# Two transformer blocks on eight cores: a second attention whose three engines each follow an order of their own

### Which function is being tuned?

```
proj = rms_norm(x, norm_mix_pre) @ w_in
q, k, v, cb, cc, cx, g_att, g_conv = split(proj)     # q, k, v, cb, cc, cx: 512 wide; gates: 1024
z    = q @ k.T / sqrt(64)                             # per head, 8 heads
log_keep = where(s < t, log_sigmoid(-z), 0)
later    = reversed_cumsum(log_keep) - log_keep
w    = where(s < t, exp(log_sigmoid(z) + later), 0)   # stick-breaking weights
y_att  = (w @ v) @ w_att_branch
y_conv = (cb * causal_dwconv(cc * cx, conv_mix_w)) @ w_conv_branch
merged = sigmoid(g_att) * y_att + sigmoid(g_conv) * y_conv
x = x + rms_norm(merged @ w_out, norm_mix_post)
```

### What does the change do?

`PLAN` becomes three lists, one for TensorE, one for ScalarE, one for VectorE. The chain of a head is cut into steps of its own: `p`, `e`, `l`, `w` on ScalarE; `m`, `u`, `c`, `d` on VectorE. The mask matmuls are gone: `m` is an add on VectorE, in place in PSUM, ahead of `p`. Two copies that rounded the mask and the identity, on ScalarE, are gone too, and the mask is loaded straight into place. Scores take the odd banks first and wait for the attended head (`at_out`), which holds an even bank, only ahead of their second half. Units stand in another order: one convolution unit ahead of the first scores, more between the pairs, nine gates and inputs after `s6`. Four convolution branch tiles (`b0` to `b3`) move ahead of or around `y8`, with their banks exchanged with the attention branch's, and two of the `br` chunks are loaded earlier, between the units' tiles.

The diff, cut:

```diff
-PLAN = """
-s6 s7 cc2 cx2 cb2 cc3 cx3 cb3 t6 ga0 a6 gc0 t7 ga1 a7
+PE_PLAN = """
+s6 ga1 ga2 cb2 gc1 ga4 gc3 gc5 gc4 ga3 t6 cx3 a6 t7
+s8 cb3 ga5 gc6 a7 gc2 ga7 ga6 t8 b0 a8 b1 b2 y8 b3
+ACT_PLAN = """
+p0 e0 cc1 p1 l0 e1 l1 k1.0 w0 k1.1 t0 w1 a0 t1 a1
+DVE_PLAN = """
+m0 m1 cx0 u0 c0 k1.0 d0 u1 c1 k1.1 t0 d1 cb0 t1 cx1
...
         def conv_bank(f):
-            return PB[:, (0, 1, 6, 7)[f % 4], 0:QN]
+            return PB[:, (2, 3, 6, 7)[f % 4], 0:QN]
         def att_bank(f):
-            return PB[:, 2 + f % 4, 0:QN]
+            return PB[:, (0, 1, 4, 5)[f % 4], 0:QN]
...
+            for n in range(EARLY_SLOTS, O_BR):
+                if n == O_BR - 6:
                     sp.wait_ge(S["un_mm"], UNIT_OF["k", 3, 1] + 1)
+                    own_weights(sp, O_BR)
+                elif n == O_BR - 4:
+                    own_weights(sp, O_BR + 1)
+                own_weights(sp, n)
...
             def stick_scores(i):
                 if i:
-                    pe.wait_ge(S["z_e"], min(i, HEADS - 1))
-                    pe.wait_ge(S["at_out"], min(i, HEADS - 1))
+                    pe.wait_ge(S["z_e"], i)
...
-                for b in range(2):
+                for b in (1, 0):
                     cols = slice(FW * b, FW * b + FW)
+                    if b == 0 and i:
+                        pe.wait_ge(S["at_out"], i)
                     for q, k, x in ((QHI, KHI, 0), (QHI, KLO, 1), (QLO, KHI, 2)):
                         for h, row in zip(heads, rows):
-                            pe.matmul(PB[:, 2 * (h % 2) + b, :], q[row, f, LOOK:QN], k[row, f, cols], start=x == 0, stop=False)
-                for h in heads:
-                    for b in range(2):
-                        ins = pe.matmul(PB[:, 2 * (h % 2) + b, :], IDR[:, :], MASK[:, FW * b:FW * b + FW], start=False, stop=True)
-                    ins.then_inc(S["z_mm"], 1)
+                            ins = pe.matmul(PB[:, 2 * (h % 2) + b, :], q[row, f, LOOK:QN], k[row, f, cols],
+                                            start=x == 0, stop=x == 2)
+                            if b == 0 and x == 2:
+                                ins.then_inc(S["z_mm"], 1)
...
+                elif kind == "b":
+                    if i == 0:
+                        pe.wait_ge(S["un_v"], evacuated(UNIT_OF["cb", 3, 0])[1])
+                        pe.wait_ge(S["at_out"], HEADS)
+                    elif i == 2:
+                        for u in (len(UNITS) - 2, len(UNITS) - 1):
+                            sem, value = evacuated(u)
+                            pe.wait_ge(S[sem], value)
+                    branch(i, 0)
...
-                if f + 1 < KT:
+                if 4 <= f + 1 < KT:
                     branch(f + 1, 0)
                 branch(f, 1)
...
+            def masked(i):
+                z = pair(i % 2)[0:stick_rows(i), :]
+                if i == 0:
+                    v.wait_ge(S["mask_in"], 16)
+                elif i == HEADS:
+                    v.wait_ge(S["mask_before_in"], 16)
+                v.wait_ge(S["z_mm"], i + 1)
+                v.tensor_tensor(z, z, MASK[:, :] if i < HEADS else MASKH[:, :], ALU.add).then_inc(S["z_masked"], 1)
```

More of the change, by code:

```diff
@@ L105 @@
 STICK_STEPS = HEADS + 1
-PLAN = """
[L111 to L114, removed]
-s6 s7 cc2 cx2 cb2 cc3 cx3 cb3 t6 ga0 a6 gc0 t7 ga1 a7
-s8 gc1 ga2 gc2 ga3 gc3 ga4 gc4 t8 ga5 gc5 ga6 a8 gc6 ga7 gc7 y8
-""".split()
+PE_PLAN = """
+q0 q1 q2 q3 x k0.0 k0.1 cc0
+s0 cx0 cc1 k1.0 k1.1 t0 cb0 a0 t1 cx1 a1
+s2 k2.0 cc3 cc2 k2.1 t2 cb1 a2 t3 a3
+s4 cx2 k3.0 k3.1 t4 gc0 ga0 a4 t5 gc7 a5
+s6 ga1 ga2 cb2 gc1 ga4 gc3 gc5 gc4 ga3 t6 cx3 a6 t7
+s8 cb3 ga5 gc6 a7 gc2 ga7 ga6 t8 b0 a8 b1 b2 y8 b3
+"""
+ACT_PLAN = """
+q0 q1 q2 q3 x k0.0 k0.1 cc0
+p0 e0 cc1 p1 l0 e1 l1 k1.0 w0 k1.1 t0 w1 a0 t1 a1
+p2 e2 p3 l2 k2.0 e3 cc3 l3 cc2 w2 k2.1 t2 w3 a2 t3 a3
+p4 e4 p5 l4 e5 l5 k3.0 w4 k3.1 t4 gc0 w5 ga0 a4 t5 gc7 a5
+p6 ga1 p7 ga2 e6 e7 l6 gc1 l7 ga4 gc3 gc5 w6 gc4 ga3 t6 w7 a6 t7
+p8 e8 ga5 l8 gc6 a7 gc2 w8 ga7 ga6 t8 y8
+"""
+DVE_PLAN = """
+q0 q1 q2 q3 k0.0 k0.1
+m0 m1 cx0 u0 c0 k1.0 d0 u1 c1 k1.1 t0 d1 cb0 t1 cx1
+m2 m3 u2 k2.0 c2 u3 d2 c3 d3 k2.1 t2 cb1 t3
+m4 m5 cx2 u4 c4 k3.0 d4 u5 c5 k3.1 t4 d5 t5
+m6 m7 cb2 u6 c6 u7 d6 c7 d7 t6 cx3 t7
+m8 cb3 u8 c8 d8 h8
+"""
 KINDS = ("q", "k", "cc", "cx", "cb", "ga", "gc")
@@ L124, in parsed @@
     return kind, int(rest[0] or 0), int(rest[1]) if len(rest) > 1 else 0
-PLAN = [parsed(step) for step in PLAN]
-UNITS = [step for step in PLAN if step[0] in KINDS]
+PE_PLAN, ACT_PLAN, DVE_PLAN = ([parsed(step) for step in plan.split()] for plan in (PE_PLAN, ACT_PLAN, DVE_PLAN))
+UNITS = [step for step in PE_PLAN if step[0] in KINDS]
 UNIT_OF = {step: u for u, step in enumerate(UNITS)}
-PLACE_OF = {step: place for place, step in enumerate(PLAN)}
 BY_VECTOR = ("q", "k", "cx", "cb")
[L133 to L137, removed]
+BY_BOTH = ("q", "k")
+assert [step for step in ACT_PLAN if step[0] in KINDS] == [s for s in UNITS if s[0] in BY_BOTH or s[0] not in BY_VECTOR]
+assert [step for step in DVE_PLAN if step[0] in KINDS] == [s for s in UNITS if s[0] in BY_VECTOR]
 def evacuated(u):
@@ L1103, in stick_scores_before @@
                 pe.wait_ge(S["qh_set"], 1 + 4 * 4)
-                banks = [(PB[0:HROWS, b, :], slice(FW * b, FW * b + FW)) for b in range(2)]
-                for dst, cols in banks:
+                for b in range(2):
+                    dst, cols = PB[0:HROWS, b, :], slice(FW * b, FW * b + FW)
                     for f in range(4):
@@ L1744, in attended_before @@
                                ACT.Copy).then_inc(S["at_out"], 1)
-            for place, (kind, i, h) in enumerate(PLAN):
-                if kind == "s":
-                    soft_part(i)
+            for kind, i, h in ACT_PLAN:
+                if kind == "p":
+                    absolute(i)
+                elif kind == "e":
+                    exp_of(i)
+                elif kind == "l":
+                    log_of(i)
+                elif kind == "w":
+                    weights(i)
                 elif kind == "t":
@@ L1757, in _ @@
                     act.activation(X1T[:, :, LOOK:QN], pair_tiles(0), ACT.Copy).then_inc(S["own_set"], 1)
[L1758 removed]
                 else:
                     unit(kind, i, h)
[L1761 to L1764 removed]
+            act.wait_ge(S["un_a"], sum(kind not in BY_VECTOR for kind, _, _ in UNITS))
             for f in range(2):
```

138 lines of the change are left out of this document (64 added, 74 removed).

### What did one profiled run look like?

The page is one execution under the profiler, slowest core; times in us unless marked ns, Lnnn a source line. Parts: engine busy times, 40 slices in busy tenths (PEclk is TensorE's granted clock), DMA queues, the critical chain, the costliest instruction groups (busy, mean ns, idle before and its releaser), DMA issues.

```text
span 977.2 us, 16162 instructions; the slowest of 8 cores (974.0 to 977.2 us)
## 1 busy us (share of the span) xinstructions
PE 939.1 (96%) x6230; PEld 839.3 (86%) x6230; DVE 576.2 (59%) x1120; ACT 472.0 (48%) x1018; POOL 232.9 (24%) x298
## 2 busy tenths in 40 slices
PE   6899999999999999999999999999999899899997
PEld 6899997888879999999987877887888887899996
DVE  5546485376639999999973147711545511256666
ACT  5324352122248999899981035423444322245444
POOL 3208423205312222223332415232100000010001
PEclk9899999999999999999999999999999999989999
DMA  8113102201211000200003234622111559999850
GB/s 272 51 49 109 65 5 84 97 33 55 87 74 55 12 13 6 98 12 12 8 12 99 97 117 152 198 70 92 44 44 44 189 171 308 340 331 328 316 193 22
DMA packets 28466, 106.66 MB, mean 109 GB/s; under 512 B 4503, under 2 KB 4915, under 8 KB 24551
## 3 DMA queue, kind: packets, MB, share of 16 engines
q1 hardware_dynamic: 19751, 82.35, 25.3%
q10 hardware_dynamic: 8464, 22.75, 6.9%
q0 software_dynamic: 176, 0.54, 0.2%
HBM read 96.71 MB, written 8.91 MB: 108 GB/s over the span
## 4 chain that ended last, share of the span: by engine, by line
PE 77%; DVE 9%; ACT 5%; issue 4%; SPq 2%; DMA 1%; POOL 1%; ACTq 0%; POOLq 0%; DVEq 0%
PE psum L675 11%; PE psum L676 11%; PE psum L677 11%; PE psum L1233 8%; PE psum L941 6%; PE psum L954 6%; PE psum L1072 5%; PE psum L973 3%; PE psum L974 3%; PE psum L975 3%; PE psum L1142 2%; PE psum L1189 1%; PE psum L1221 1%; DVE softplus_part L2247 1%; SPq L467 1%
## 5 line engine op out<-in xcount | busy, mean ns | idle before, releaser
L954 PE MATMUL psum<-ident,probs 128*128 128x128 f32 (+1 forms) x576 | 93.8, 272 | 2.2 <-DVE probs_t_meta L2124 1.2
L542 POOL TENSOR_TENSOR w_ring<-w_staging,w_ring 128x1024 fp32r<-128x1024 f32 (+1 forms) x38 | 93.3, 2456 | 3.2
L675 PE MATMUL psum<-u,w_ring 128*128 128x260 f32 (+1 forms) x256 | 90.0, 351 | 4.2 <-POOL w_ring L542 4.2
L1598 ACT ACTIVATE probs<-psum,minus_max 128x348 f32<-128x348 f32 x192 | 91.9, 559 | 1.9 <-DVE minus_max L2148 1.5
L1233 PEld LDWEIGHTS psum<-x_times_gain,own_w 128*128 128x128 f32 x704 | 84.5, 196 | 5.1 <-issue 3.5
L1233 PE MATMUL psum<-x_times_gain,own_w 128*128 128x130 f32 x704 | 84.9, 280 | 3.4 <-ACT x_times_gain L1786 3.4
L676 PE MATMUL psum<-u,w_ring 128*128 128x260 f32 (+1 forms) x256 | 88.1, 344 | 0.0
L677 PE MATMUL psum<-u,w_ring 128*128 128x260 f32 (+1 forms) x256 | 87.8, 343 | 0.0
L2128 DVE TENSOR_TENSOR probs_t<-psum,probs_t 128x512 fp32r<-128x512 f32 x128 | 82.4, 686 | 8.5 <-ACT probs_t L1562 6.5
L1562 ACT ACTIVATE probs_t<-psum 128x512 fp32r<-128x512 f32 x128 | 72.8, 597 | 20.2 <-PE psum L954 13.0
L973 PE MATMUL psum<-probs_t,v_hi_ones_lo 128*128 128x256 f32 x256 | 76.9, 300 | 1.2 <-DVE attended L2139 1.2
(11 more groups left out here) (309 smaller groups left out, 2341.5 us busy)
## 6 DMA issues: line engine op xcount, KB each, us to landing
own_w<-weights_up SPq DMA_DIRECT2D x22, 1024.0 KB, 10.2
w_staging<-weights_split SPq DMA_DIRECT2D x33, 512.0 KB, 3.6
own_w<-weights_in SPq DMA_DIRECT2D x32, 512.0 KB, 4.5
own_w<-in_w_down SPq DMA_DIRECT2D x11, 1024.0 KB, 7.8
x_again<-in_x ACTq DMA_DIRECT2D x16, 256.0 KB, 2.7
scratch_x<-h ACTq DMA_DIRECT2D x8, 512.0 KB, 2.7
own_w<-weights_br SPq DMA_DIRECT2D x4, 1024.0 KB, 12.7
own_w<-weights_out SPq DMA_DIRECT2D x4, 1024.0 KB, 11.5
```

What stands on the lines that cost most here:

```text
L542: pool.tensor_tensor(lo[:, 0:width], WS[:, s, 0:width], plain(hi[:, 0:width]), ALU.subtract).then_inc(S["w_split"], 1)
L675: pe.matmul(dst, sh, mh, start=first, stop=False)
L954: ins = pe.transpose(PB[0:rows, 3 + g, P * (kt % 4):P * (kt % 4) + P], PR[:, i % 2, first:first + rows], IDENT[:, :])
L1598: act.activation(PR[:, i % 2, KPART * b:KPART * (b + 1)], PB[:, b, 0:KPART], ACT.Exp, bias=NB[:, i % 2:i % 2 + 1], scale=-1.0).then_inc(S[ ...
```

### How long did it take before?

| what | us |
|---|---|
| median of 3 runs (979.54, 980.8, 1002.52) | 980.8 |
| the profiled execution | 979.0 |
| its span on the slowest core, core 1 | 977.2 |
| spans of the eight cores | 974.0 to 977.2 |
| TensorE busy in the span | 939.1 |

### What happened to the run time?

Faster: a run takes 1.4% less time than it did.

The changed kernel ran in 966.99 us (median) against 980.66: a ratio of 0.986, 95% interval [0.984, 0.988]: faster, clear of the noise, by less than 2%. The forecast was 966.5, with a range of 963 to 971. The profiled execution took 965.8 us (forecast 966.2), its span 964.0 on core 0.

A forecast was written before the change was run, and what follows sets the result against it. TensorE, busy 939.1 of 977.2 us, was taken as the bound. Mask 4.7 plus waits and clock 9.1, less 1.0 of new costs, gave 12.8 us off 979.0: 966.2, raised to 966.5, range 963 to 971.

The forecast's parts named there:

- The waits ahead of the scores: Next pair's scores waited for the attended head's copy, 1.2 us in three; the odd banks' half was to cover it.
- The waits for the turned weights: Before `a0`, `a2`, `a4`, 2.3 us in three; gone with ScalarE's copy for `t` ahead of the second head's last exponential.
- The idle time that stays: TensorE idle between 658 us and the out projection: about 1.3 us left instead of 7.8, no wait over 0.6.
- The wait at `cc2`: Second pair: `cc2` needs the bank of `k2.0`, whose low part takes 7.6 us against TensorE's 7.4; new wait of 0.2.
- The dense run's loads: Nine units in a row after `s6` may wait for weight tiles: 0.5 us allowed, from 0 to 1.0.
- Wait (4): A unit's 2.5 us wait for ScalarE's copy of `cc2`, behind two heads' chains; gone with ScalarE's new list.
- The clock: Four units after the 2.48 us wait took 8.93 us instead of 7.3; the 1.6 us of lower clock goes too.
- The add's price: Each of nine VectorE mask adds, 128x1024 in PSUM, taken at 1.22 us, upper end 2.29.
- the slower rival: Adds lengthen TensorE's waits and lower the clock: 982 us, decided at an add of about 3.3 us; chance 0.02.
- The dear end of 2.29: Rival that the PSUM add costs 2.29 us, like the running sum, shrinking the gain by 3.5 to 970; chance 0.08.
- Moved branch tiles: `b0` to `b3` around `y8` cover copies and VectorE's pick of the heads; all 16 tiles stay, cost nothing.
- The lower clock of dense work: Rival that denser TensorE work lowers the clock of itself, 24 us over 150 us of dense work: 990; chance 0.01.

The follow-up runs named there:

- the filling: Kernel before with 20, then 10 unused matmuls in TensorE's 2.5 us wait: median 1026.6 us (kernel before beside it 1025.7) and 999.9 us (1000.3).
- add_thrice: Changed kernel with each VectorE mask add done three times in a row: median 1008.6 us, kernel before beside it 1001.3.
- changed_again: Changed kernel measured once more, unchanged: median 1015.4 us, kernel before beside it 1025.7.
- mask_on_tensore: Changed kernel with the old mask matmuls back on TensorE and no VectorE add, all orders kept: median 1007.0 us, kernel before beside it 1014.8.

### Why the prediction held, and where its steps missed

| term | predicted | measured |
|---|---|---|
| mask off TensorE | 4.7 | 4 x 1.04 + 0.60 = 4.8; put back: 4.1 to 4.7 |
| idle TensorE, 7.8 before | 1.3 left | 0.5 left |
| lower clock | 1.6 | 1.65 |
| in all | 12.8 | 4.8 + 7.3 + 1.65 = 13.7 |

- **The total** came nearer than its parts, in part by luck: the gain was put 0.9 us too low, and the 979.3 that it was taken from lies 1.4 under the median of the kernel before.
- **The waits ahead of the scores** went for the reason given: with the old order of banks they come back. **The waits for the turned weights** went as the trace has it, ScalarE's copy for `t0` (696.89) ahead of the second exponential (699.48); no run has that order alone. `t1`, which was to "just hold" by 0.4 us, held by 0.3: the exponential ended at 700.54, `t1` started at 700.85.

```profile
696.89 0.59 ACT L1741 ACTIVATE stick_w_t<-psum 128x512 f32<-128x512 f32 x1
699.48 1.06 ACT L1732 ACTIVATE softplus<-softplus 128x1024 f32<-128x1024 f32 x1 [2.00 <-DVE softplus L2280]
700.85 1.09 PE L1142 MATMUL psum<-ident,softplus 128*128 128x128 f32 x8
...
712.83 3.76 PE L1088 MATMUL psum<-h_own_t,own_w 128*128 128x132 f32 x32
713.68 0.68 DVE L2231 TENSOR_TENSOR k_lo<-psum,k_hi 128x512 fp32r<-128x512 f32 x1
```

- **The idle time that stays** was over-sized: 1.3 us (new costs of 1.0 and the old 0.3 for a tile of weights) for 0.5 on core 0 and 0.3 to 1.1 on the eight cores. `a3` waits 0.25 (0.3 said). The wait at `cc2` didn't come: from the end of the scores (707.15) to the end of the low part it took 7.2 us and not 7.6, and `cc2`, the second of the two units at 712.83, came after 7.5 and not 7.4. The dense run's loads cost 0.27 on core 0, 0 to 0.8 on others (0.5 said). A wait at a tile of weights was one of the prediction's own signs of being wrong. These 0.8 us are most of the 0.9 between 12.8 and 13.7.
- **Wait (4)** was put down to ScalarE's copy standing behind two chains. That step failed as a cause: with this copy alone moved, TensorE waits 2.48 us for VectorE's product instead. In the changed kernel the wait is gone with the units in another order and VectorE on its own list as well; no run shows which of the two it took. The size was right.
- **The clock** step was right in size (1.6, measured 1.65) and, by the filling, in cause. As a rule it was too simple: after a wait of the same 2.48 us, one unit later, the clock stayed at 1.00 on all eight cores.
- **The add's price** was the row that was taken; add_thrice shows that the slower rival is real at 3.75 us; that it decides from 3.3 on, where it was put, is a straight line between two runs. The dear end of 2.29 was not the dearest row of this size: the profile of the kernel before has a TENSOR_TENSOR at 2.37 (L2085); as the add took 1.23, nothing hung on it.
- **Moved branch tiles** cost nothing only because they cover: waits of 1.2 us come back without them, 0.7 to 1.0 by the time.
- **The lower clock of dense work** was dismissed by one stretch of one core. One of the five first executions of the changed kernel, 993.11 us, had four cores at a mean clock of 0.94 to 0.97, and most of the later ones had such cores: one profile could not exclude it. By changed_again it costs the changed kernel what it costs the kernel before, some 39 us a core.
- **Not taken apart** by any run: the new order of the units against the lists of ScalarE and VectorE, and the earlier loads of the two `br` chunks.

### What carries over to other kernels?

Moving work to an idle engine paid here only where the longer chain still ended ahead of the engine that waits for it: the same add made the kernel 4.2 us slower under the old list and was part of 13.7 us under three. When a wait is to be removed, follow the next unit's buffer too: the wait may just change its name. Price the lower clock behind a wait separately, by filling it; a filling longer than the wait gave its gain back in both places.

### What did the runs show of the hardware?

- An fp32 matmul of 128x130 counts as two rows and 0.23 us (20 matmuls: 40 rows, 4.64 us), twice what was planned for the first fillings.
- The granted clock has a third value here. TensorE alone, core 2 of mask_on_tensore, 110 us of unbroken work:

```profile
740.00:850.00 110.00, 110.00 (x713) 0.81 0.55 184
```
